# A hybrid decoder layer on eight cores: tile entry, set-up of the SSM, conv inputs and state outputs placed differently in the order of work

**Trace summary.** The page is one execution under the profiler, slowest core; times in us unless marked ns, Lnnn a source line. Parts: engine busy times, 40 slices in busy tenths (PEclk is TensorE's granted clock), DMA queues, the critical chain, the costliest instruction groups (busy, mean ns, idle before and its releaser), DMA issues.

```text
span 1653.4 us, 29309 instructions; the slowest of 8 cores (1629.0 to 1653.4 us)
## 1 busy us (share of the span) xinstructions
PE 1343.9 (81%) x11094; PEld 729.0 (44%) x11094; DVE 893.2 (54%) x1552; ACT 469.3 (28%) x829; POOL 374.6 (23%) x369
## 2 busy tenths in 40 slices
PE   3469987797454787868955999888899999999995
PEld 2236754355233443334534555354444544544442
DVE  5675258127739658756010359887633233233886
ACT  2247242112222465411433420012300411401322
POOL 4323001804701839602800000000000000000433
PEclk8779999999677797889987999999999999999998
DMA  8634451575989451127168324500222112112112
GB/s 179 148 103 123 108 162 38 117 195 158 196 203 240 139 146 26 49 60 184 38 167 215 72 45 139 129 1 27 51 52 41 37 26 52 26 26 52 77 64 77
DMA packets 58822, 164.80 MB, mean 100 GB/s; under 512 B 14623, under 2 KB 31199, under 8 KB 50333
## 3 DMA queue, kind: packets, MB, share of 16 engines
q1 hardware_dynamic: 51373, 119.40, 25.4%
q0 software_dynamic: 6160, 41.44, 13.5%
q10 hardware_dynamic: 1152, 2.10, 0.4%
HBM read 162.56 MB, written 38.72 MB: 122 GB/s over the span
## 4 chain that ended last, share of the span: by engine, by line
PE 51%; DVE 19%; DMA 11%; POOL 8%; issue 7%; ACT 2%; DVEq 1%; SPq 0%; POOLq 0%; ACTq 0%
PE PS L1152 19%; PE PS L1162 16%; PE PS L1176 7%; DMA WSL<-winsc 4%; PE PS L1341 4%; DMA XJ<-usc 2%; DMA XS<-xp 2%; POOL XH L971 2%; POOL XH L970 2%; POOL SCR L969 2%; POOL SCR L968 2%; DMA WA<-winsc 1%; PE PS L1200 1%; DVE G L1919 1%; DVE XH L1625 1%
## 5 line engine op out<-in xcount | busy, mean ns | idle before, releaser
L1162 PE MATMUL PS<-WSL,H 128*128 128x512 bf16 x1088 | 241.5, 379 | 9.0 <-DVE H L2068 9.0
L1399 ACT ACTIVATE H<-PS,VECS 128x432 bf16<-128x432 f32 (+1 forms) x160 | 98.3, 622 | 311.3 <-PE PS L1152 311.3
L962 POOL DMA_DIRECT2D WSL<-wall x26 | 14.6, 560 | 755.6 <-PE PS L1162 312.1
L1152 PE MATMUL PS<-XB,WSL 128*128 128x440 bf16 (+1 forms) x800 | 162.4, 361 | 17.7 <-DMA W<-wall 8.3
L1162 PEld LDWEIGHTS PS<-WSL,H 128*128 128x128 bf16 x1088 | 105.9, 98 | 138.4 <-issue 11.0
L2142 DVE TENSOR_TENSOR R<-PS,R 128x512 f32<-128x512 f32 x136 | 94.0, 691 | 124.1 <-PE PS L1162 124.1
L2068 DVE TENSOR_TENSOR H<-H 128x432 bf16<-128x432 bf16 (+1 forms) x160 | 69.8, 446 | 127.4 <-ACT H L1399 126.5
L1176 PE MATMUL PS<-XB,WSL 128*32 128x220 bf16 (+1 forms) x2048 | 128.1, 424 | 9.0 <-ACT XH L1398 9.0
L1152 PE MATMUL PS<-X,WSL 128*128 128x432 bf16 (+1 forms) x640 | 122.6, 353 | 5.6 <-DVE X L2124 5.6
L1152 PEld LDWEIGHTS PS<-XB,WSL 128*128 128x128 bf16 x800 | 79.5, 101 | 93.5 <-issue 30.2
L1152 PE MATMUL PS<-X,WS 128*128 128x432 bf16 (+1 forms) x640 | 119.6, 347 | 0.0
(11 more groups left out here) (213 smaller groups left out, 2093.2 us busy)
## 6 DMA issues: line engine op xcount, KB each, us to landing
WSL<-wall POOLq DMA_DIRECT2D x26, 1024.0 KB, 9.6
X<-gsc SPq DMA_DIRECT2D x32, 523.0 KB, 13.6
WSL<-winsc SPq DMA_DIRECT2D x12, 1024.0 KB, 8.0
WA<-winsc SPq DMA_DIRECT2D x8, 1024.0 KB, 6.8
XS<-xp SPq DMA_DIRECT2D x15, 512.0 KB, 7.3
R<-xp SPq DMA_DIRECT2D x15, 512.0 KB, 5.6
yp<-R SPq DMA_DIRECT2D x15, 512.0 KB, 2.6
WS<-wall POOLq DMA_DIRECT2D x5, 1024.0 KB, 9.2
```

Of the source, the lines that this page charges most:

```text
L1152: ins = MM(PS[:, b, 0:nt], lhsT=wm[:, kc, o4 * 128:(o4 + 1) * 128], rhs=rhs[:, kc, :], start=(kc == 0), stop=(kc == 7))
L1162: ins = MM(PS[:, b, :], lhsT=cols(act, 128 * r, 128)[:, kc, :], rhs=wm[:, kc, :], start=(kc == 0 and bias is None), stop=(kc == 7))
L1399: return ACT.activation(out=out, in_=in_, func=func, bias=bias, scale=scale)
```

**Timings so far.**

| | us |
|---|---|
| time, median of 3 runs (lowest to highest) | 1656.24 (1654.19 to 1661.36) |
| the profiled execution's own time | 1654.52 |
| its span, slowest core (all cores 1629.0 to 1653.4) | 1653.4 |
| PE busy in the span | 1343.9 (81%) |
| DVE busy | 893.2 (54%) |
| ACT busy | 469.3 (28%) |
| POOL busy | 374.6 (23%) |
| the chain that ended last: PE, DVE, DMA, POOL, issue | 51%, 19%, 11%, 8%, 7% |

**Task.**

```python
def trunk_layer(x, h0_re, h0_im, conv_buf, p):
    proj = x @ p['w_in'] + p['b_in']
    u, cg = proj[..., :o1], proj[..., o1:o2]
    gate_a = jax.nn.sigmoid(proj[..., o2:o3])
    gate_b = jax.nn.sigmoid(proj[..., o3:])
    y, h_re, h_im = s5_scan(u, h0_re, h0_im, ...)      # diagonal complex SSM
    z = jax.nn.gelu(y)
    za = z * jax.nn.sigmoid(z @ p['w_glu'] + p['b_glu'])
    pa = za @ p['w_a_out']
    glu = cg[..., :CONV_WIDTH] * jax.nn.sigmoid(cg[..., CONV_WIDTH:])
    hist = jnp.concatenate([conv_buf.astype(glu.dtype), glu], axis=1)
    new_buf = hist[:, -(CONV_K - 1):]
    cv = causal_depthwise_conv(hist, p['conv_w'], p['conv_b'])
    cv = jax.nn.silu(layer_norm(cv, p['conv_ln_g'], p['conv_ln_b']))
    pb = cv @ p['w_b_out'] + p['b_b_out']
    mix = (gate_a * pa + gate_b * pb) @ p['w_o'] + p['b_o']
    x = layer_norm(ALPHA * x + mix, p['ln1_g'], p['ln1_b'])
    hdn = jnp.square(jax.nn.relu(x @ p['w_ff1'] + p['b_ff1']))
    ff = hdn @ p['w_ff2'] + p['b_ff2']
    x = layer_norm(ALPHA * x + ff, p['ln2_g'], p['ln2_b'])
    return x, h_re, h_im, new_buf
```

**Change tried.** The entry of tile 1 moves two steps later in G0, and the set-up and `pre_b` steps move later and further apart. In the conv stage the `pre_c` steps come every three chunks on DVE and PE, and the conv inputs of groups 2 to 7 are issued on ScalarE's queue. The copy of old conv rows goes from conv chunk 30 to the point ahead of the load of kw. In the SSM output the ten state outputs stand at every fourth chunk, from 3, where they stood at every chunk from 2; the five row loads move from chunks 14 and 17 to 48, and the two `gains` steps in wg from 2 and 20 to 8 and 24. `act_program` is built ahead of `pe_program`.

```diff
-SET_UP = {("G0", 0): 0, ("G0", 2): 1, ("G0", 3): 2, ("G0", 4): 3, ("G0", 5): 4}
-PRE_B_DVE = {("G0", 6): 0, ("G1", 0): 1, ("G1", 2): 2, ("G1", 4): 3, ("G1", 6): 4, ("U0", 0): 5, ("U0", 4): 6, ("U0", 8): 7}
-PRE_B_PAD = {("G0", 7): 0, ("G1", 1): 1, ("G1", 3): 2, ("G1", 5): 3, ("G1", 7): 4, ("U0", 1): 5, ("U0", 5): 6, ("U0", 9): 7}
-PRE_B_PE = {("G1", 0): 0, ("G1", 2): 1, ("G1", 4): 2, ("G1", 6): 3, ("U0", 0): 4, ("U0", 3): 5, ("U0", 7): 6, ("U0", 11): 7}
+LATER = [0, 2, 0, 0, 0]
+
+SET_UP = {("G0", 0): 0, ("G0", 4): 1, ("G0", 6): 2, ("G1", 0): 3, ("G1", 2): 4}
+PRE_B_DVE = {("G1", 1): 0, ("G1", 3): 1, ("G1", 5): 2, ("G1", 7): 3, ("U0", 1): 4, ("U0", 4): 5, ("U0", 7): 6, ("U0", 10): 7}
+PRE_B_PAD = {("G1", 2): 0, ("G1", 4): 1, ("G1", 6): 2, ("U0", 0): 3, ("U0", 2): 4, ("U0", 5): 5, ("U0", 8): 6, ("U0", 11): 7}
+PRE_B_PE = {("G1", 3): 0, ("G1", 5): 1, ("G1", 7): 2, ("U0", 1): 3, ("U0", 3): 4, ("U0", 6): 5, ("U0", 9): 6, ("U0", 12): 7}
...
-PRE_C_DVE = {5 + 4 * e: e for e in range(8)}
-PRE_C_PE = {9 + 4 * e: e for e in range(8)}
+PRE_C_DVE = {5 + 3 * e: e for e in range(8)}
+PRE_C_PE = {12 + 3 * e: e for e in range(8)}
-STATE_OUT = {2 + k: k for k in range(10)}
+STATE_OUT = {3 + 4 * k: k for k in range(10)}
...
         def x4_load(c):
             xv, xsv = x4(c)
             SP.wait_ge(*AT["gl", LAST, c])
-            if c >= 2:
-                SP.wait_ge(*P_CV.at(0, 5 * (c - 2) + LAST))
             for s in range(4):
                 src = gsc[128 * c:128 * c + 128, s:s + 2092].rearrange("(j c) t -> c j t", c=32)
                 SP.dma_start(out=xv[32 * s:32 * s + 32], in_=src).then_inc(*x4_in[c % 2].inc())
@@ -823,7 +823,7 @@
...
-                n = k - 1 - ENTRY_TR
+                n = k - (1 if t > 0 else LATER[1]) - ENTRY_TR
...
-            if (k, "x") in [(5 * c + 5, "x") for c in range(6)]:
-                x4_load(k // 5 + 1)
...
-            if k == 30:
-                SP.dma_start(out=ncv_s.rearrange("(s r) d -> s r d", r=HP)[:, 0:HP - TC, :],
-                             in_=sconv_nat.rearrange("(s r) d -> s r d", r=HP)[:, TC:HP, :]).then_inc(*cv_out.inc())
...
+        SP.dma_start(out=ncv_s.rearrange("(s r) d -> s r d", r=HP)[:, 0:HP - TC, :],
+                     in_=sconv_nat.rearrange("(s r) d -> s r d", r=HP)[:, TC:HP, :]).then_inc(*cv_out.inc())
         load("s2", ("kw", 0), kwsc[0], P_BO.at(0, 39), *(AT["kw", e] for e in range(4)))
         load("wd0", ("kw", 1), kwsc[1], *(AT["kw", e] for e in range(4, 8)))
...
-            if k == 14:
+            if k == 48:
                 row_load(BC0, 0, "ln_in_g", G_SCAN.at(LAST))
                 row_load(BC1, 1, "ln_in_b")
+                row_load(BC4, 4, "b_o", P_SS.at(0, 9))
                 row_load(BC2, 2, "ln1_g")
-            if k == 17:
                 row_load(BC3, 3, "ln1_b", D_SST.at(0, 9))
-                row_load(BC4, 4, "b_o", P_SS.at(0, 9))
...
-                if t < LAST and 0 <= k - ENTRY_TR < len(PIECES[t + 1]):
-                    entry_tr(PIECES[t + 1][k - ENTRY_TR])
+                if t < LAST and 0 <= k - LATER[t + 1] - ENTRY_TR < len(PIECES[t + 1]):
+                    entry_tr(PIECES[t + 1][k - LATER[t + 1] - ENTRY_TR])
...
+        def x4_load(c):
+
+            xv, xsv = x4(c)
+            ACT.wait_ge(*AT["gl", LAST, c])
+            ACT.wait_ge(*P_CV.at(0, 5 * (c - 2) + LAST))
+            for s in range(4):
+                src = gsc[128 * c:128 * c + 128, s:s + 2092].rearrange("(j c) t -> c j t", c=32)
+                ACT.dma_start(out=xv[32 * s:32 * s + 32], in_=src).then_inc(*x4_in[c % 2].inc())
+                src = sgsc[128 * c:128 * c + 128, s:s + 621].rearrange("(j c) t -> c j t", c=32)
+                ACT.dma_start(out=xsv[32 * s:32 * s + 32], in_=src).then_inc(*x4_in[c % 2].inc())
+            AT["x4", c] = x4_in[c % 2].last()
...
                 if t < LAST:
-                    entry_step(t + 1, k)
+                    entry_step(t + 1, k - LATER[t + 1])
...
+            if t == LAST and c < 6:
+                x4_load(c + 2)
             ssm_in("C", k)
             pre_c(k)
...
                 if t < LAST:
-                    entry_step(t + 1, k)
+                    entry_step(t + 1, k - LATER[t + 1])
                 if (f"G{t}", k) in SET_UP:
                     set_up[SET_UP[f"G{t}", k]]()
...
-            if k == 2:
+            if k == 8:
                 gains(0, BC0, BC1, (AT["bc", "ln_in_g"], AT["bc", "ln_in_b"], AT["bc", "b_o"]))
-            if k == 20:
+            if k == 24:
                 gains(1, BC2, BC3, (AT["bc", "ln1_g"], AT["bc", "ln1_b"], AT["bc", "b_ff2"]))
...
     pool_program()
+    act_program()
     pe_program()
-    act_program()
     dve_program()
 
 
```

More of the change, by code:

```diff
@@ L256, in glu @@
             order.extend([("ga_", t, k), ("gb_", t, k)])
-            if t < LAST and 0 <= k - ENTRY_TR < len(PIECES[t + 1]):
-                entry(PIECES[t + 1][k - ENTRY_TR])
+            if t < LAST and 0 <= k - LATER[t + 1] - ENTRY_TR < len(PIECES[t + 1]):
+                entry(PIECES[t + 1][k - LATER[t + 1] - ENTRY_TR])
             pre_b(f"G{t}", k)
```

**Effect.** New time over old: 0.996, so close to no change.

The changed kernel took 1650.93 us against 1655.87 us for the kernel before (medians of 20 runs each). The ratio is 0.996, with a 95% interval of 0.9949 to 0.9971: faster by 0.4%, where 1621 us was forecast. In some executions the cores of one die ran at a lower clock and took longer; they are left out of every ratio here.

What follows compares the result with a forecast made beforehand. The prediction took TensorE, mostly waiting in stretches on the chain, to set the kernel's end. Gains of 17 us (SSM output), 8 us (start) and 10 us (conv) summed to 35 us off: 1621 us, range 1598 to 1645.

Steps and rivals of the forecast that it cites:

- The SSM output, 17 us: SSM output: 6.5 us from the state store, 8 us from two XJ transfers, 3 us from earlier issue; 17 us in all.
- the 19 us transfer: SSM output: an XJ load said to take 19 us because row loads share the DMA engines.
- excess over 8 us: SSM output: two XJ transfers exceed the 8 us of one with rows landed by 16 us; half was to go.
- The start, 8 us: GLU of tiles 0 and 1: moving VectorE's 26 us wait for tile 1's x two steps later gains 8 us.
- The conv, 10 us: Early conv: inputs no longer behind matrix loads and stores, first output set-up three chunks later; 10 us gained.
- The other side that was named, 1671 us: Conv: matrix loads 30 us slower, scan held, only 15 us of other terms stay; 1671 us, chance of slower 0.07.

**Why the prediction was wrong.**

The prediction was 1621 us, the sum of three gains (17 us in the SSM output, 8 us at the start, 10 us in the conv); 1650.93 us was measured, against 1655.87 us before.

**The main cause.** The change gains its time in the SSM output and loses nearly as much in the conv, which grew from 171.3 to 187.2 us (times of stages are medians over the eight cores). In the conv the set-up of the SSM output (`pre_c`) goes in eight steps, 0 to 7: VectorE makes a product, TensorE a block of matmuls, VectorE and ScalarE empty the block. The last four steps now stand at earlier chunks of TensorE's order. TensorE's block of step 6 can't start until the block of step 5 is emptied, and VectorE gets to that only behind the four scan steps of tile 2 and one product after them (10 us): on the slowest core the block starts at 546 to 547 us in both kernels. With the block behind chunk 33, six conv chunks were left after it and took 19.5 us; behind chunk 30, nine were left and took 31.3 us, of which 4.3 us are a wait for the last conv input, which ScalarE issues late for the same reason. The runs show it. With the set-up back at every fourth chunk, and nothing else undone, the conv took 173.8 us and the ratio to the kernel before fell from 0.996 to 0.9906: of the 13 us that the conv got back some 9 us reach the end. With only the last four steps back at their old places it was 0.9869, and with only the first four back it was 1.0004.

**The SSM output, 17 us: right in size, not in all its parts.** The step was that state stores hold SyncE and row loads share the DMA engines with the XJ loads. The stage went from 77.9 to 61.3 us. With this part alone put into the kernel before, the ratio was 0.9919 (0.9897 to 0.9941), some 13 us off (0.0081 of 1657 us), and no later stage gave anything back. TensorE's waits in the stage on the slowest core, before (828 to 917 us) and after (830 to 907 us):

```profile
PE PS L1257 <- DMA XJ<-usc: 29.4, 4, 10.9
PE PS L1333 <- DVE LNA L1952: 8.9, 5, 5.0
```

```profile
PE PS L1253 <- DMA XJ<-usc: 19.6, 4, 12.7
```

The wait ahead of the states' transposes is gone (L1333), and a third of the wait for XJ. But the 19 us transfer was put down to the rows wrongly. The rows had landed by 878.0 us, and that XJ load was issued at 876.67 us, together with two weight loads by GpSimd (POOL):

```profile
876.74 1.08 POOL L962 DMA_DIRECT2D WSL<-wall  x2 [52.06 <-PE PS L1262]
```

In the changed kernel an XJ load still takes 16.40 us beside the same two weight loads (issued at 871.20 us), though the first row load is issued only at 893.99 us. So most of that transfer's excess over 8 us stayed, by this reading of the trace, and that the total came out near 17 us is in part luck. How the gain divides between stores and row loads, and what the weight loads cost, was not tried.

**The start, 8 us: the stage was right, the sum wrong.** The step was that VectorE stands 26 us for tile 1's x, and that with this wait two steps later TensorE gets ahead. The 26 us are the length of the transfer; VectorE itself stood idle for 3.84 us of it in the kernel before:

```profile
49.81 0.69 DVE L1635 BATCH_NORM_STATS2 ST<-XS 128x6 f32<-128x512 f32 x1 [3.84 <-DMA XS<-xp]
```

TensorE did get ahead: the GLU of tile 1 began 10.5 us earlier. But the prediction took off only a part for the set-up that moves to the next tile, and by the start of the conv 0.9 us was left. VectorE's work was moved, not shortened: in the GLU of tile 1 TensorE waited 10.75 us for the normalised rows and 5.42 us for a GLU product behind the moved set-up, and its waits there rose from 12.5 to 17.6 us on the slowest core. At the end no gain shows: the kernel with the parts of the GLU and of the SSM output (0.9902) can't be told from the one with that of the SSM output alone (0.9919), though the intervals alone would leave room for up to some 8 us.

**The conv, 10 us: the wrong sign; this step failed.** The prediction reads TensorE's idle 45 of 75 us early in the conv, and credits a freer order and the first set-up three chunks later. The wait that this was to remove did go: TensorE had waited 21.0 us for the product of the first set-up step. But 18.9 us of waiting for the conv's input of group 2 took its place, with the DMA engines busy 0.94 of the time from 405 to 480 us (0.93 before). Group 2 began 5.2 us earlier, group 4 0.6 us later: the gain in the conv's first half was nothing. The loss in its last quarter was not looked for. The step read only 405 to 480 us and did not ask where the last set-up steps would fall. Going from every fourth to every third chunk moves the first block later (chunk 9 to 12) and the last earlier (37 to 33), in front of work on VectorE that does not move.

**The other side that was named, 1671 us: partly right.** It had the denser set-up hold the scan and a second queue slow the matrix loads by 30 us. The scan was hardly held: VectorE's last scan step of tile 2 ended at 532.9 us, and at 530.4 us before. What was held was TensorE, by the emptying of blocks behind the scan steps. The matrix loads were not slowed: they landed in 13.5 us (median), and in 13.6 us before. The queue did not matter in sum: with the conv inputs back on SyncE and the spacing kept, the conv took 188.7 us, and with the spacing undone the kernel was as fast with ScalarE's queue (0.9906) as without (0.9902). The large conv input lands in 15.6 us (median) from ScalarE's queue and in 15.0 us from SyncE's, and the DMA engines were as busy with either (0.94 and 0.93). The Trainium skill says in "DMA: Bandwidth & Descriptors", section "Issuing engines are not separate DMA queues", that transfers from any issuing engine run on the same 16 DMA engines and interleave; these times agree.

**What to carry to other kernels.**

A place in one engine's order is not a time. An idle engine in front of busy DMA engines is not a gain either: here one 21 us wait of TensorE was removed, and a 19 us wait for a load stood behind it. Before a block is moved to an earlier chunk, ask which engine must have cleared the block ahead of it and what fixed work stands in front of that engine; if that work ends at the same time, the earlier place only leaves more chunks behind the wait. Respacing a row of steps moves its two ends in opposite directions, so both have to be read. And a load that is handed to another engine's queue takes on the waits of that engine's program: the last conv input was issued at 549.4 us by ScalarE, behind its part of emptying a block, and at 523.4 us by SyncE before.

**What the runs showed of the hardware.**

The product that VectorE makes for a step of the SSM output's set-up took longer once GpSimd (POOL) had begun to scan. Its first instruction (L1821, 128x512 f32 from two tiles in SBUF), from 500 to 532 us and from 533 to 548 us in the changed kernel, where the scan of tile 2 starts at 533.0 us (count, then busy us and mean ns):

```profile
L1821 DVE TENSOR_TENSOR UA<-CRE,PW 128x512 f32<-128x512 f32 x2 | 1.4, 692 | 0.3 <-DVE XH L1893 0.2
```

```profile
L1821 DVE TENSOR_TENSOR UA<-CRE,PW 128x512 f32<-128x512 f32 x2 | 2.3, 1144 | 0.3 <-DVE XH L1893 0.2
L1843 DVE TENSOR_TENSOR KWE<-PS,TDD 32x64 bf16<-32x64 f32 x8 | 1.8, 221 | 0.2
```

The instruction went from 692 to 1144 ns, and the whole product from 5.7 us (506.5 to 512.2) to 9.9 us (533.1 to 543.1), which is a part of what TensorE's late block waits for. L1843, which reads one tile from PSUM and one from SBUF, took 221 ns on both sides. The Trainium skill says in "SBUF — State Buffer", section "Who interferes with whom", that a VectorE instruction with two inputs in SBUF contends with a GpSimd instruction that reads SBUF, and that one with at most one, outside the 2-port modes, does not; the two durations agree. That GpSimd is the cause was not tried by a run of its own, but the change follows the scan where the scan moves. In the kernel with only the last four set-up steps back at their old places GpSimd starts 5 us earlier, and so do the long instructions:

```profile
513.52 0.69 DVE L1821 TENSOR_TENSOR UA<-CRE,PW 128x512 f32<-128x512 f32 x1 [0.24 <-DVE XH L1893]
528.00 0.75 POOL L964 TENSOR_TENSOR SCR<-HCAR,ARP 128x320 f32<-128x320 f32 x1 [47.51 <-DVE XH L1893]
528.09 1.20 DVE L1821 TENSOR_TENSOR UA<-CRE,PW 128x512 f32<-128x512 f32 x1 [0.24 <-DVE XH L1893]
```
